# Attention scores of two heads side by side in TensorE's rows, or one head at a time

**Profiler page.** One profiled execution on the slowest core, in us unless ns is written; L12 is line 12 of the kernel. 1 busy time (PEld: TensorE's weight loads), 2 busy tenths in 40 slices (PEclk: granted clock), 3 DMA queues, 4 the chain that ended last, 5 costly groups with the idle time before them and its releaser, 6 DMA issues. The chain is left out here.

```text
span 1879.9 us, 38594 instructions
## 1 busy us (share of the span) xinstructions
PE 1737.2 (92%) x17168; PEld 1507.2 (80%) x17168; DVE 1018.7 (54%) x1527; ACT 651.1 (35%) x1067; POOL 88.7 (5%) x115
## 2 busy tenths in 40 slices
PE   6999999889999999999999988887499999999998
PEld 5888888889979989897777767776377888888877
DVE  3236676456625636556664455654756535353554
ACT  3242245543423323433334244332244322121322
POOL 7000000010000000100000000000002000000020
PEclk9999999889999999979999999999799999999999
DMA  5211120212222222312221100000142222322221
GB/s 167 90 68 46 57 91 24 92 46 71 109 90 90 90 90 91 112 63 89 80 101 69 62 9 4 4 4 10 52 189 107 90 90 90 110 92 90 90 90 67
DMA packets 29132, 144.57 MB, mean 77 GB/s; under 512 B 6315, under 2 KB 9659, under 8 KB 14380
## 3 DMA queue, kind: packets, MB, share of 16 engines
q1 hardware_dynamic: 24828, 133.58, 20.0%
q0 software_dynamic: 3856, 7.87, 1.5%
q10 hardware_dynamic: 288, 0.73, 0.1%
HBM read 134.82 MB, written 8.91 MB: 76 GB/s over the span
## 5 line engine op out<-in xcount | busy, mean ns | idle before, releaser
L228 DVE TENSOR_TENSOR w_w_lo<-w_w_raw,w_w_hi 128x2048 fp32r<-128x2048 f32 x66 | 151.3, 2292 | 184.3 <-ACT w_w_hi L215 183.9
L240 PE MATMUL f_bank<-u_hi,w_w_hi 128*128 128x258 f32 x704 | 201.3, 286 | 5.9 <-DVE u_lo L1485 3.4
L241 PE MATMUL f_bank<-u_hi,w_w_lo 128*128 128x258 f32 x704 | 200.2, 284 | 0.0
L242 PE MATMUL f_bank<-u_lo,w_w_hi 128*128 128x258 f32 x704 | 198.8, 282 | 0.0
L240 PE MATMUL g_bank<-g_y_hi,g_w_hi 128*128 128x512 f32 x384 | 151.0, 393 | 16.5 <-DVE g_w_lo L228 12.2
L242 PE MATMUL g_bank<-g_y_lo,g_w_hi 128*128 128x512 f32 x384 | 150.2, 391 | 0.0
L241 PE MATMUL g_bank<-g_y_hi,g_w_lo 128*128 128x512 f32 x384 | 150.1, 391 | 0.0
L215 ACT ACTIVATE g_w_hi<-g_w_raw 128x2048 fp32r<-128x2048 f32 x45 | 85.9, 1910 | 166.9 <-PE g_bank L242 165.2
L240 PEld LDWEIGHTS f_bank<-u_hi,w_w_hi 128*128 128x128 f32 x704 | 133.0, 189 | 7.2 <-issue 6.3
L215 ACT ACTIVATE w_w_hi<-w_w_raw 128x2048 fp32r<-128x2048 f32 x66 | 125.8, 1906 | 32.0 <-PE f_bank L242 32.0
L228 DVE TENSOR_TENSOR g_w_lo<-g_w_raw,g_w_hi 128x2048 fp32r<-128x2048 f32 x45 | 108.4, 2408 | 48.4 <-ACT g_w_hi L215 48.3
(11 more groups left out here) (516 smaller groups left out, 3922.4 us busy)
## 6 DMA issues: line engine op xcount, KB each, us to landing
g_w_raw<-in_w_ff SPq DMA_DIRECT2D x32, 1024.0 KB, 4.8
w_w_raw<-in_w_in SPq DMA_DIRECT2D x30, 1024.0 KB, 4.8
w_w_raw<-in_w_ffn_in SPq DMA_DIRECT2D x22, 1024.0 KB, 4.8
w_w_raw<-in_w_ffn_out SPq DMA_DIRECT2D x12, 1024.0 KB, 4.8
w_w_raw<-in_w_o SPq DMA_DIRECT2D x4, 1024.0 KB, 4.9
gate_pre<-rw_t POOLq DMA_DIRECT2D x16, 256.0 KB, 2.3
g_w_raw<-in_w_up SPq DMA_DIRECT2D x4, 1024.0 KB, 8.8
g_branch<-gate_pre SPq DMA_DIRECT2D x4, 1024.0 KB, 11.8
```

The source lines that it names most:

```text
L228: nc.vector.tensor_tensor(R.lo[:, r, 0:size], R.raw[:, r, 0:size], R.hi[:, r, 0:size].bitcast(F32), ALU.subtract).then_inc(R.split, 1)
L240: nc.tensor.matmul(out, w_hi, u_hi, start=start, stop=False)
L241: nc.tensor.matmul(out, w_lo, u_hi, start=False, stop=False)
L242: return nc.tensor.matmul(out, w_hi, u_lo, start=False, stop=stop)
```

**Starting point.**

- median of 3 runs: 1881.67 us (1877.86 to 1882.63)
- profiled execution, its own time: 1881.67 us
- its span: 1879.9 us
- granted TensorE clock, mean: 0.972
- TensorE busy (matmul): 1737.2 us, 92%
- TensorE busy (weight load): 1507.2 us, 80%
- VectorE busy: 1018.7 us, 54%
- ScalarE busy: 651.1 us, 35%
- DMA: 144.57 MB, mean 77 GB/s

**Computes.**

```python
# first layer, per head: 64 features contracted
s_loc = jnp.einsum('bhrcd,bhrikd->bhrcik', qg, k_rows) + bias
s_meta = jnp.einsum('bhrcd,bmhd->bhrcm', qg, km)
p = jax.nn.softmax(jnp.concatenate([s_loc, s_meta], axis=-1), axis=-1)

# second layer, per head: 64 features contracted
qb = q.reshape(b, nb, BLOCK, ATTN_KV_HEADS, ATTN_GROUP, HEAD_DIM)
scores = jnp.einsum('bnqhgd,bnkhd->bnhgqk', qb, kw) * (HEAD_DIM ** -0.5)
probs = jax.nn.softmax(jnp.concatenate([scores, sink_logit], axis=-1), axis=-1)[..., :-1]
out = jnp.einsum('bnhgqk,bnkhd->bnqhgd', probs, vw)
```

**Patch.** Each head's score product is issued by itself, one in every step and not two in every second one. It waits until one more step back of scores has been read, and the heads of the second attention come in plain order. The products, their columns and what the other engines do for a head stay as they are.

```diff
--- before.py
+++ after.py
@@ -775,26 +775,22 @@
                     next(half_gemm)
 
             def scores(i):
-
-                c, h0 = divmod(i, NA_H)
+                c, hh = divmod(i, NA_H)
                 first, count = near(c)
                 if i >= 2:
-                    pe.wait_ge(s_read, i)
+                    pe.wait_ge(s_read, i - 1)
                 else:
-                    pe.wait_ge(mix_lo2, 4)
-                q = lambda half: acc[rows_of[half], h0 // 2, META + P * c:META + P * c + P]
-                keys = lambda half, a, b: acc[rows_of[half], 4 + h0 // 2, a:b]
-                rows_of = (slice(0, 64), slice(64, 128))
+                    pe.wait_ge(mix_lo2, 3 + i)
+                hp = slice(64 * (hh % 2), 64 * (hh % 2) + 64)
+                q = acc[hp, hh // 2, META + P * c:META + P * c + P]
+                b = 4 + i % 2
                 if first == 0:
-                    for half in range(2):
-                        nc.tensor.matmul(bank[:, 4 + half, 0:META + P * count], q(half), keys(half, 0, META + P * count),
-                                         start=True, stop=True).then_inc(s_done, 1)
+                    last = nc.tensor.matmul(bank[:, b, 0:META + P * count], q, acc[hp, 4 + hh // 2, 0:META + P * count], start=True, stop=True)
                 else:
-                    for half in range(2):
-                        nc.tensor.matmul(bank[:, 4 + half, META:META + P * count], q(half),
-                                         keys(half, META + P * first, META + P * (first + count)), start=True, stop=True)
-                    for half in range(2):
-                        nc.tensor.matmul(bank[:, 4 + half, 0:META], q(half), keys(half, 0, META), start=True, stop=True).then_inc(s_done, 1)
+                    nc.tensor.matmul(bank[:, b, META:META + P * count], q, acc[hp, 4 + hh // 2, META + P * first:META + P * (first + count)],
+                                     start=True, stop=True)
+                    last = nc.tensor.matmul(bank[:, b, 0:META], q, acc[hp, 4 + hh // 2, 0:META], start=True, stop=True)
+                last.then_inc(s_done, 1)
 
             def turn(i):
                 count = near(i // NA_H)[1]
@@ -830,7 +826,7 @@
             scores(0)
             for i in range(NI):
                 run_half(per_step[i][0])
-                if i % 2 and i + 1 < NI:
+                if i + 1 < NI:
                     scores(i + 1)
                 if i == 0:
                     pe.wait_ge(mt_copied, 1)
@@ -1632,10 +1628,6 @@
             ks = [b for b in (n - 1, n, n + 1) if 0 <= b < NB]
             return ks, 3 * P - P * len(ks)
 
-        def head(i):
-
-            return 4 * (i % 2) + i % 8 // 2
-
         @block.sync
         def _(sp):
             load_phase(sp, R, qkv, io["w_in2"][0:3])
@@ -1753,15 +1745,13 @@
             pe.wait_ge(tq_read, 2 * NB)
 
             def scores(i):
-
-                n = i // 8
+                n, hh = divmod(i, 8)
                 ks, c0 = keys(n)
                 if i >= 2:
-                    pe.wait_ge(s_read, i)
-                for half in range(2):
-                    hp = slice(64 * half, 64 * half + 64)
-                    nc.tensor.matmul(bank[:, 4 + half, c0:3 * P], q_t[hp, i % 8 // 2, P * n:P * n + P],
-                                     k_t[hp, P * ks[0]:P * ks[-1] + P], start=True, stop=True).then_inc(s_done, 1)
+                    pe.wait_ge(s_read, i - 1)
+                hp = slice(64 * (hh // 4), 64 * (hh // 4) + 64)
+                nc.tensor.matmul(bank[:, 4 + i % 2, c0:3 * P], q_t[hp, hh % 4, P * n:P * n + P],
+                                 k_t[hp, P * ks[0]:P * ks[-1] + P], start=True, stop=True).then_inc(s_done, 1)
 
             def turn(i):
                 ks, c0 = keys(i // 8)
@@ -1941,7 +1931,7 @@
                     read_heads(g - AHEAD + NB)
 
             def read_o(i):
-                n, hh = i // 8, head(i)
+                n, hh = divmod(i, 8)
                 act.wait_ge(o_done, i + 1)
                 act.wait_ge(r_done, i + 1)
                 at = 64 * (hh // 4)
```

**After the run.**

| | before | with the change |
|---|---|---|
| median | 1882.15 us (1877.86 to 1884.73, 4 runs) | 1904.57 us (1903.39 to 1907.55, 4 runs) |
| span of the profiled execution | 1879.9 us | 1902.2 us |
| TensorE busy (matmul) | 1737.2 us | 1761.9 us |
| granted clock, mean | 0.972 | 0.973 |

A forecast was written before the change was run, and what follows sets the result against it. TensorE was taken to set the time where the change acts. Lost overlap adds 24 us (bare) to 32 us (with switches), less 2 to 3 us saved; it took 27 us, giving 1909 us, range 1900 to 1915.

The forecast's parts named there:

- The main cause of the slowdown: Score products, both attentions: paired heads run at the same time; issued alone, 16 products of each width lose their partner.
- The second cause: Score products between dense products: entering and leaving costs more than the bare price, 1.1 us for 384 columns, 0.88 for 256.
- bare products: Both attentions: start to next start, 0.85 us for 384 columns and 0.64 for 256, 16 of each, 24 us.
- entering and leaving: Both attentions: 16 products at 1.1 us and 16 at 0.88, switches from and to dense products included, 32 us.
- 2 to 3 us of waits: Saved: bank wait looser by one read, and the first attention's last steps hide some extra; together 2 to 3 us.
- The strongest way to no slowdown: Score pairs: overlap only modelled, halves taken in turn, nothing lost, about 1880 us; chances given: same 0.03, faster 0.02.
- That the order of the heads matters by itself: Experiments' rival, second attention: same 64 rows loaded in succession cost; alternating order nearer the old kernel by several us; no chance given.

**Why the prediction was right, and where its sum was off.**

The forecast was 1909 us (1900 to 1915); 1904.57 was measured, 22.4 us slower where 27 us had been forecast. Part of how close that is, is chance: the median of the unchanged kernel was 1882.15 us on one occasion and 1874.92 us on another, so the clock and other differences between executions move the result by more than the 4.6 us between forecast and measurement. Span times mean granted clock (roughly the time at full clock throughout), which is steadier, puts the loss at 25.9 us, against 20 runs of the unchanged kernel.

- The main cause of the slowdown, forecast and shown: two score products of 64 features each had lain in the two halves of TensorE's rows and ran at the same time. Issued alone, each takes as long as the pair did. With the pairs, their places and their waits left alone and only the two heads put into the same half, in the second attention, a pair of 384 columns went from 0.85 to 1.48 us, one of 256 columns from 0.64 to 1.06 us, and the program got 0.46% slower (0.27 to 0.66%), 8.3 us by span times granted clock.
- How it could be read in the profile before: the four records of a pair of 64x384 products spanned 0.92 us, and the two records of one 128x384 product alone 0.91 us. The Trainium skill, page "TensorE: Matmul & The Clock Gate", section "Why this matters for your kernels", says that a product with few contraction rows takes as long as one with 128 and that the gain lies in running several at once, each in its own row group. The traces agree: a 64x384 product alone spans 0.91 us after the change.
- The second cause, counted in the forecast with the first: a product that stands alone also pays its own start. In the second attention this is the difference between pairs in one half (192.20 us) and single issue (196.60 us), 4.4 us for 16 products, 0.28 us each. Single issue also removed 1.1 us of idle time there, so without that the separate starts cost about 5.5 us, 0.34 us each.
- Both attentions are bound by TensorE (79.12 of 81.10 us busy in the first, 184.38 of 185.60 in the second before), so nearly all of it reached the end: +12.3 and +11.1 us. Each alone made the program slower by 0.81% and 0.96%.
- The step that missed is the size of the sum. The prediction had reckoned 24 us with bare products and 32 us with entering and leaving, less 2 to 3 us of waits, and took 27 us. The two attentions gained 23.4 us. Three terms were off. First, the price with entering and leaving, 1.1 and 0.88 us, was slightly too high: it took off dense products of 512 columns at 0.21 us, but their starts lie 0.23 us apart. A lone score product of 384 columns takes 1.51 us from the dense start ahead of it to the second one behind it (965.18 to 966.69), which leaves 1.05 us, and with 256 columns 0.84 us in the same way; over both attentions that is 30 us in place of 32.
- Second, the relief from waits was larger than the 2 to 3 us forecast. In the second attention TensorE's idle time fell from 1.2 to 0 us. In the first the idle time in the records fell by only 0.8 us (2.0 to 1.2), but the starts show more. In the kernel before, two dense records often held TensorE for longer when transposes of the probabilities came next:

```profile
288.00 0.40 PE L765 MATMUL m_bank<-m_mix_hi,w_w_lo 128*128 128x264 f32 x2
288.24 0.40 PE L765 MATMUL m_bank<-m_mix_lo,w_w_hi 128*128 128x264 f32 x2
...
289.40 0.41 PE L765 MATMUL m_bank<-m_mix_hi,w_w_lo 128*128 128x264 f32 x2
289.90 0.52 PE L812 MATMUL m_bank<-consts,m_at 128*128 128x128 f32 x3
```

It is 0.24 us to the next start in the first place and 0.50 in the second. At the 22 places in the first attention where a transpose follows a dense product, the start of the one lies on average 0.25 us behind the start of the other before and 0.12 us with the change, 2.9 us in all (sums of 5.6 and 2.7 us). The trace with the change in the first attention alone has 2.7 us too, the three others with the old first attention 5.6 us. What held TensorE at these places isn't shown.
- Third, the sum had no term for the clock. The second attention lost 3.4 us to the lower clock before and 1.7 us after the change, so its 11.1 us would have been about 12.8 us at equal clock. Both traces with the old second attention lose 3.4 us there and all four with an altered one 1.7 us, so this hardly is the chance of one execution. With the three terms, 30 less 4.1 of waits less 1.7 of clock is 24 us, against 23.4 measured.
- Not forecast either: with the longer first attention the lower clock behind it comes later. The stage behind that attention took 45.7 us at 0.94 in place of 49.6 us at 0.82, and the next one 2.3 us more. Both kernels with the new first attention show it, none of the four others does. Together the two stages give back 1.6 us.
- The strongest way to no slowdown, that the overlap in the records was only modelled, is refuted by the pairs in one half. That the order of the heads matters by itself is refuted too: with the change in the second attention alone, single issue in the alternating order takes 196.70 us there and in plain order 196.60 us.

What stays open is why the stretches of lower clock moved or became shorter. No run tested what triggers them.

A product of 64 rows also starts later behind a dense product than one of 128 rows does. In the kernel before, the start of an fp32 product over 128 rows follows the start of the dense product ahead of it after 0.23 us (948.83 to 949.06), the start of a score product after 0.33 us (950.88 to 951.21):

```profile
948.83 0.39 PE L1728 MATMUL a_bank<-u_lo,w_w_hi 128*128 128x512 f32 x1
949.06 0.83 PE L1787 MATMUL a_bank<-a_qkv,a_pt 128*128 128x128 f32 x6
...
950.88 0.40 PE L1728 MATMUL a_bank<-u_lo,w_w_hi 128*128 128x512 f32 x1
951.21 0.92 PE L1763 MATMUL a_bank<-a_k_t,q_t 64*128 64x384 f32 x4
```

The Trainium skill, page "TensorEngine Tiling (Array Packing)", section "Key Properties", says that a change of the tiling mode drains TensorE. The gap of 0.10 us is in line with that; no run here isolates it.

**What to carry to other kernels.**

Two products that contract 64 features each are worth placing in different halves of the partitions and issuing back to back: the second is free, here 0.42 us for 256 and 0.64 us for 384 fp32 columns. Keeping the two together, in whatever halves, saved another 0.28 us for each pair. To see whether a pair overlaps, compare the span of its records with that of one product of the same columns; the sum of the records' lengths doesn't tell. And where one engine has no slack, read a new wait of another engine (15 us more for VectorE here) as a symptom.

**What the hardware showed beside this.**

Executions of one kernel differ by where the granted clock falls. The stage ahead of the second attention has the same code in all six kernels here and took 98.1 us at a clock of 0.90 in four profiles and 91.8 us at 0.96 in two:

```profile
794.50:886.30 91.80, 83.86 (x551) 75.54 (x549) 58.25 (x93) 39.15 (x61) 0.39 (x1) 0.96 0.24 83
```

This 6.3 us is nearly as large as one of the effects that were sought. The lengths of single stages, and span times clock, agreed for two kernels whose medians lay 5.6 us apart: the change in the second attention alone, with the heads in plain and in alternating order.
